# A streaming encoder step: cached keys handed over transposed, first stream loads asked for earlier, and the expert loop cut down to overflow rounds

### What is the reference?

```
...
h = rmsnorm(x, g_mix)
dq, dk, dv, gqkv, ga, gb, gz = jnp.split(h @ w_in, cuts, axis=-1)
...
# sampled streams: the cached keys and values stand before the new ones
k_all = jnp.concatenate([past_k.astype(dk.dtype), dk], axis=1).reshape(B, P + T, DA_HEADS, 2, DA_DH)
v_all = jnp.concatenate([past_v.astype(dv.dtype), dv], axis=1)
o_da = diff_attn_core(dq, k_all, v_all, P + jnp.arange(T), jnp.arange(P + T), lam)
...
o_g, s_new = gated_delta_rule(cq, ck, cv, g, beta, s_prev)
...
x = x + mix @ w_out
x = x + cross_attn(rmsnorm(x, g_cross), mem_k, mem_v, w_cq, w_co)
x = x + hier_moe(rmsnorm(x, g_ffn).reshape(B * T, D_MODEL), w_grp, b_grp, w_rt, b_rt,
                 w_gate, w_up, w_down).reshape(B, T, D_MODEL)
...
```

### Which lines change?

It has three parts. (1) The host hands over the cached keys of both attentions already transposed (`diff_keys`, `mem_keys`); a stream's key load is 8 KB for each partition, and the scores read the load's slot. The key transposes, their copies and their semaphores are gone; the cross attention's `X_STAGES` and the stage numbers change, while scores, weights, value product and the last transposes keep their places among the products. (2) `streams_sync` is split into a "first" and a "rest"; for the cross attention, "first" stands ahead of the wait for the prompt's attention. (3) `LOOP_AT` is 16: round 15 is written out, and the loop holds overflow rounds only, at least one. The gather for the loop's first round stands among the written-out rounds; each loop round's gather fetches the rows of the round after it, the last one those of a spare column. The order of SP's reads of register values at the end changes with it.

```diff
-LOOP_AT = NE // 2 - 1
+LOOP_AT = NE // 2
...
-        das_pe = steps("da_stream_pe", "f0 f1 f2 f3 sc pT pv oT")
-        das_dve = steps("da_stream_dve", "q f1 f3 sn mx mx2 mxm sum r c cm pT")
-        das_act = steps("da_stream_act", "f0 f2 p pn pv o")
+        das_pe = steps("da_stream_pe", "sc pT pv oT")
+        das_dve = steps("da_stream_dve", "q sn mx mx2 mxm sum r c cm pT")
+        das_act = steps("da_stream_act", "p pn pv o")
...
-        def streams_sync(sp, first_unit, ck, cvv, s_pe):
+        def streams_sync(sp, first_unit, ck, cvv, s_pe, part):
...
+                w = W[:, (first_unit + k) % 2, 0:4096]
+                keys = ck[b] if isinstance(b, int) else ck[bass.ds(b, 1)].rearrange("o p m -> (o p) m")
+                values = cvv[0][b] if isinstance(b, int) else cvv[0][bass.ds(b, 1)].rearrange("o t h c -> (o t) h c")
+                sp.dma_start(w[:, 0:2048], keys).then_inc(s_kv[k], 16)
+                n = values.shape[0] // P
+                sp.dma_start(w[:, 2048:4096].rearrange("p (m c) -> p m c", m=n),
+                             values.rearrange("(t p) h c -> p t (h c)", p=P)).then_inc(s_kv[k], 16)
+
+            if part == "first":
+                one(0, 0)
+                one(1, 1)
+                return
             with sp.Fori(1, NB // 2) as i:
...
-            if stage < 4:
-                f = stage
-                if f == 0:
-                    pe.wait_ge(s_kv[k], (b - k) * 16 + 32)
-                    pe.wait_ge(das_act["pv"], das_act.after(b - 1, "pv"))
...
-                for i in range(4):
-                    mm = nc.tensor.transpose(quarters(bank[6])[:, i, :], kk[:, i, f * P:(f + 1) * P], ident)
-                mm.then_inc(das_pe.step(f"f{f}"), 1)
-            elif stage == 4:
-                pe.wait_ge(das_dve["f3"], das_dve.after(b, "f3"))
-                pe.wait_ge(das_act["f2"], das_act.after(b, "f2"))
+            if stage == 4:
+                pe.wait_ge(s_kv[k], (b - k) * 16 + 32)
+                pe.wait_ge(das_dve["q"], das_dve.after(b, "q"))
                 pe.wait_ge(das_act["o"], das_act.after(b - 1, "o"))
...
-                    nc.tensor.matmul(bank[7][32 * h:32 * h + 32, :], s_q[:, h, :], kt[:, h, :], start=True, stop=True)
+                    nc.tensor.matmul(bank[7][32 * h:32 * h + 32, :], s_q[:, h, :], kk[:, h, :], start=True, stop=True)
...
-        X_STAGES = [[0, 1], [2, 3], [4], [], [5], [6], [7], []]
+        X_STAGES = [[], [], [0], [], [2], [4], [6], []]
...
-                    mm = nc.tensor.transpose(quarters(bank[6 + f % 2])[:, i, :], src, ident)
-                mm.then_inc(xs_pe.step(f"f{f}"), 1)
-            elif stage == 4:
-                pe.wait_ge(xs_dve["f3"], xs_dve.after(b, "f3"))
-                pe.wait_ge(xs_act["f2"], xs_act.after(b, "f2"))
+            if stage == 0:
+                pe.wait_ge(s_kv[k], (b - k) * 16 + 32 + 32 * (NB // 2))
+                pe.wait_ge(xs_dve["q"], xs_dve.after(b, "q"))
+                pe.wait_ge(xs_act["pv"], xs_act.after(b - 1, "pv"))
                 for c in range(2):
                     for h in range(H):
-                        mm = nc.tensor.matmul(bank[7][32 * h:32 * h + 32, 0:MEM], c_q[:, 2 * h + c, :], c_KT[:, 2 * h + c, :],
+                        mm = nc.tensor.matmul(bank[7][32 * h:32 * h + 32, 0:MEM], c_q[:, 2 * h + c, :], kk[:, 2 * h + c, :],
                                               start=c == 0, stop=c == 1, skip_group_check=True)
...
-        pair_all, token_all = us(NDUO), us(NDUO)
+        pair_all, token_all = us(NDUO), us(NDUO + 1)
...
+            nc.vector.tensor_copy(token_all[:, NDUO:], iota[:, 0:1]).then_inc(r_dve.step("spare"), 1)
...
-            ts(table_u[:, 0:1], n_rounds, float(NE // 2 - LOOP_AT), None, ALU.add).then_inc(r_dve.step("tabn"), 1)
+            ts(table_u[:, 0:1], n_rounds, 1.0, None, ALU.max).then_inc(r_dve.step("tabn"), 1)
...
             for q in range(LOOP_AT):
-                if q + 3 < LOOP_AT:
+                if q + 3 <= LOOP_AT:
                     pool.wait_ge(e_pe["tr1"], e_pe.after(q, "tr1"))
                     gather(q % 3, token_all[:, q + 3:q + 4])
...
                 pool.wait_ge(e_dve["cols"], e_dve.after(pool.snap(i - LOOP_AT), "cols"))
+                pool.wait_ge(e_pe["tr1"], e_pe.after(i, "tr1"))
                 gather(LR, token_col)
...
                 dve.wait_ge(s_y[LK], stores_before(LOOP_AT, i))
-                dve.wait_ge(s_xg[LR], gathers(LOOP_AT, i - 1))
-                nc.vector.tensor_copy(token_col, token_all[:, bass.ds(i, 1)])
+                dve.wait_ge(s_xg[LR], gathers(LOOP_AT, i))
+                nc.vector.tensor_copy(token_col, token_all[:, bass.ds(i + 1, 1)])
...
             for t in range(NT):
                 sp.wait_ge(f2_dve["y"], f2_dve.after(t, "y"))
+                if t == 0:
+                    sp.wait_ge(s_xg[LR], gathered)
...
-            streams_sync(sp, UNIT["da0"], a["cache_diff_k"], a["cache_diff_v"], das_pe)
+            streams_sync(sp, UNIT["da0"], a["diff_keys"], a["cache_diff_v"], das_pe, "first")
+            streams_sync(sp, UNIT["da0"], a["diff_keys"], a["cache_diff_v"], das_pe, "rest")
...
+            streams_sync(sp, UNIT["x0"], a["mem_keys"], a["cache_mem_v"], xs_pe, "first")
             sp.wait_ge(x_dve["o1"], x_dve.after(NTP - 1, "o1"))
             sp.wait_ge(x_pe["pv1"], x_pe.after(NTP - 1, "pv1"))
             sp.wait_ge(s_out, n_out[0])
             sp.dma_start(conv[:, 0:4096].rearrange("p (c n) -> p c n", n=512), w_co[:, :, cols(1)]).then_inc(s_co[1], 16)
-            streams_sync(sp, UNIT["x0"], a["cache_mem_k"], a["cache_mem_v"], xs_pe)
+            streams_sync(sp, UNIT["x0"], a["mem_keys"], a["cache_mem_v"], xs_pe, "rest")
...
+    keys = arrays.pop("cache_diff_k")[0]
+    arrays["diff_keys"] = _np.ascontiguousarray(keys.transpose(0, 3, 2, 1)).reshape(NB, P, H * keys.shape[1])
+    keys = arrays.pop("cache_mem_k")[0]
+    keys = keys.reshape(NB, MEM, H, 2, P).transpose(0, 4, 2, 3, 1)
+    arrays["mem_keys"] = _np.ascontiguousarray(keys).reshape(NB, P, 2 * H * MEM)
```

More of the change, by code:

```diff
@@ L945, in das_pe_stage @@
                 mm.then_inc(das_pe.step("pv"), 1)
-            else:
+            elif stage == 7:
                 pe.wait_ge(das_act["pv"], das_act.after(b, "pv"))
@@ L950, in das_act_stage @@
         def das_act_stage(act, b, stage):
-            if stage in (0, 2):
-                act.wait_ge(das_pe[f"f{stage}"], das_pe.after(b, f"f{stage}"))
-                nc.scalar.copy(s_KT[:, 512 * stage:512 * stage + 512], bank[6][:, :]).then_inc(das_act.step(f"f{stage}"), 1)
-            elif stage == 4:
+            if stage == 4:
                 act.wait_ge(das_dve["mxm"], das_dve.after(b, "mxm"))
@@ L972, in das_dve_stage @@
                 nc.vector.tensor_copy(s_q[64:128, 0:4, 16:32], sq_[64:128, :, bass.ds(b * TB, TB)]).then_inc(das_dve.step("q"), 1)
-            elif stage in (1, 3):
-                dve.wait_ge(das_pe[f"f{stage}"], das_pe.after(b, f"f{stage}"))
-                nc.vector.tensor_copy(s_KT[:, 512 * stage:512 * stage + 512], bank[6][:, :]).then_inc(das_dve.step(f"f{stage}"), 1)
             elif stage == 4:
@@ L1710, in xs_pe_stage @@
                 mm.then_inc(xs_pe.step("pT"), 1)
-            elif stage == 6:
+            elif stage == 4:
                 pe.wait_ge(xs_dve["pT"], xs_dve.after(b, "pT"))
@@ L1717, in xs_pe_stage @@
                 mm.then_inc(xs_pe.step("pv"), 1)
-            else:
+            elif stage == 6:
                 pe.wait_ge(xs_act["pv"], xs_act.after(b, "pv"))
@@ L1724, in xs_act_stage @@
         def xs_act_stage(act, b, stage):
-            if stage in (0, 2):
-                act.wait_ge(xs_pe[f"f{stage}"], xs_pe.after(b, f"f{stage}"))
-                nc.scalar.copy(c_KT[:, 2 * stage:2 * stage + 2, :],
-                               bank[6][:, :].rearrange("p (c m) -> p c m", c=2)).then_inc(xs_act.step(f"f{stage}"), 1)
-            elif stage == 4:
+            if stage == 0:
                 act.wait_ge(xs_dve["mx"], xs_dve.after(b, "mx"))
                 nc.scalar.activation(c_P, bank[7][:, 0:MEM], ACT.Exp, bias=c_mx, accum_out=c_sum).then_inc(xs_act.step("p"), 1)
-            elif stage == 6:
+            elif stage == 4:
                 act.wait_ge(xs_pe["pv"], xs_pe.after(b, "pv"))
                 nc.scalar.copy(c_o, bank[7][:, 0:MEM]).then_inc(xs_act.step("pv"), 1)
-            elif stage == 7:
+            elif stage == 6:
                 act.wait_ge(xs_pe["oT"], xs_pe.after(b, "oT"))
@@ L1819, in build_encoder_step @@
                       "A0 lg gmax gs ge4 gsum gtop gq gq2 gidx msk0 msk1 ml m1 d1 q1 q1b i1 oh1 ml2 m2 d2 q2 q2b i2 oh2 "
-                      "dm A one pos cnt capq nover ends starts over own far slotv s1a s1 s2a s2 past duo spot as id0 id "
+                      "dm A one spare pos cnt capq nover ends starts over own far slotv s1a s1 s2a s2 past duo spot as id0 id "
                       "e0 e1 pf p1 p2 p3 p4 token pu cmp blk min tab0 tab cmp2 nr tabn w0 w1a w1 w2")
```

(6 more changed lines are left out.)

49 lines of the change are left out of this document (9 added, 40 removed).

### What does the profiler show before the change?

One profiled execution on the slowest core, in us unless ns is written; L12 is line 12 of the kernel. 1 busy time (PEld: TensorE's weight loads), 2 busy tenths in 40 slices (PEclk: granted clock), 3 DMA queues, 4 the chain that ended last, 5 costly groups with the idle time before them and its releaser, 6 DMA issues.

```text
span 1347.7 us, 13887 instructions
## 1 busy us (share of the span) xinstructions
PE 1112.0 (83%) x5446; PEld 633.5 (47%) x5446; DVE 415.8 (31%) x859; ACT 271.3 (20%) x559; POOL 148.8 (11%) x175
## 2 busy tenths in 40 slices
PE   5999999996888778999799998699938978878440
PEld 3544555543677666666354558344423422222110
DVE  2001232323664756534421013133352111111105
ACT  2000366634332323210200003122100100000001
POOL 1000355501010100100200000000101111100003
PEclk9999999997998989999899998799968988889765
DMA  9211013101113211500644200653695999999346
GB/s 261 63 63 62 1 63 141 63 0 68 63 64 109 73 67 62 157 0 0 217 181 155 100 0 1 249 187 125 251 387 223 427 423 428 424 426 426 157 199 265
DMA packets 76099, 223.54 MB, mean 166 GB/s; under 512 B 18011, under 2 KB 27099, under 8 KB 67214
## 3 DMA queue, kind: packets, MB, share of 16 engines
q1 hardware_dynamic: 70388, 202.19, 39.4%
q0 software_dynamic: 5616, 20.45, 3.8%
q10 hardware_dynamic: 42, 0.17, 0.1%
HBM read 201.39 MB, written 21.40 MB: 165 GB/s over the span
## 4 chain that ended last, share of the span: by engine, by line
PE 58%; issue 17%; DMA 14%; DVE 7%; ACT 2%; POOL 1%; SPq 1%; POOLq 0%; DVEq 0%; ACTq 0%
PE bank L427 18%; PE bank L423 15%; DMA sb_ew2b<-w_expert 10%; PE bank L2149 5%; PE bank L1086 3%; PE bank L2173 2%; DMA sb_xg<-h_rows,sb_small 1%; PE bank L1626 1%; PE bank L1696 1%; DMA pair_rows<-sb_yb,sb_small 1%; PE bank L2136 1%; DMA sb_W<-cache_mem_v 1%; PE bank L733 1%; PE bank L1091 1%; PE bank L753 1%
## 5 line engine op out<-in xcount | busy, mean ns | idle before, releaser
L427 PE MATMUL bank<-sb_W,sb_act_a 128*128 128x512 f32 x480 | 218.5, 602 | 1.7 <-issue 1.0
L423 PE MATMUL bank<-sb_act_a,sb_W 128*128 128x512 f32 (+1 forms) x768 | 214.7, 438 | 1.3 <-DVE sb_act_a L355 1.3
L423 PEld LDWEIGHTS bank<-sb_act_a,sb_W 128*128 128x128 f32 x768 | 116.6, 192 | 93.8 <-issue 92.0
L427 PEld LDWEIGHTS bank<-sb_W,sb_act_a 128*128 128x128 f32 x480 | 88.5, 193 | 101.0 <-issue 99.4
L1086 PE MATMUL bank<-sb_x 128*128 128x128 f32 x512 | 69.5, 287 | 9.7 <-DVE sb_x L1475 6.2
L1086 PEld LDWEIGHTS bank<-sb_x 128*128 128x128 f32 x512 | 62.9, 197 | 16.4 <-DVE sb_x L1475 6.6
L2149 PE MATMUL bank<-sb_ew0a,sb_xgT 128*64 128x512 f32 x112 | 59.2, 689 | 9.4 <-DMA sb_ew0b<-w_expert 9.3
L2149 PE MATMUL bank<-sb_ew0b,sb_xgT 128*64 128x512 f32 x112 | 59.2, 689 | 0.0
L2234 DVE TENSOR_TENSOR sb_hid<-bank,sb_sg 128x256 f32<-128x256 f32 x17 | 7.2, 425 | 162.7 <-ACT sb_sg L2198 162.7
L427 PE MATMUL bank<-sb_W 128*128 128x512 f32 x128 | 56.0, 593 | 1.4 <-DVE sb_W L355 1.4
L2198 ACT ACTIVATE sb_sg<-bank 128x256 f32<-128x256 f32 x17 | 6.5, 385 | 245.2 <-PE bank L2149 245.2
(11 more groups left out here) (411 smaller groups left out, 1702.1 us busy)
## 6 DMA issues: line engine op xcount, KB each, us to landing
sb_W<-w_in SPq DMA_DIRECT2D x7, 2048.0 KB, 8.3
sb_ew0a<-w_expert SPq DMA_DIRECT2D x7, 2048.0 KB, 27.4
sb_ew0b<-w_expert SPq DMA_DIRECT2D x7, 2048.0 KB, 31.7
sb_ew1a<-w_expert SPq DMA_DIRECT2D x5, 2048.0 KB, 31.2
sb_ew1b<-w_expert SPq DMA_DIRECT2D x5, 2048.0 KB, 35.7
sb_ew2a<-w_expert SPq DMA_DIRECT2D x5, 2048.0 KB, 32.1
sb_ew2b<-w_expert SPq DMA_DIRECT2D x5, 2048.0 KB, 34.5
sb_W<-cache_diff_k SPq DMA_DIRECT2D x8, 1024.0 KB, 5.3
```

Source lines behind the costliest of these rows:

```text
L423: mm = nc.tensor.matmul(out[:, 0:cols.stop - cols.start], slot(unit)[:, c, m * P:(m + 1) * P], src[:, c, cols], start=c == 0, stop=c == KC ...
L427: mm = nc.tensor.matmul(out[:, :], src[:, c, ja * P:(ja + 1) * P], w, start=c == 0, stop=c == KC - 1)
```

### What were the times without the change?

| | |
|---|---|
| median of 3 runs | 1347.88 us (1343.88 to 1351.48) |
| the profiled execution | 1349.51 us, span of its instructions 1347.7 us |
| PE busy | 1112.0 us, 83% of the span |
| DVE, ACT, POOL busy | 415.8, 271.3, 148.8 us |
| mean granted TensorE clock | 0.919 of full |
| read and written | 223.54 MB, 166 GB/s over the span |
| chain that ended last | PE 58%, issue 17%, DMA 14%, DVE 7% |

### What was predicted before the run?

Bounds taken: DeltaNet stage by waits for DVE, ACT and POOL, projection by full PE, expert rounds by weight transfers, then idle loop waits. Terms -28.5 (projection), -28.9 (expert loop), +3 (clock) sum to -54.4: 1293.5 us, range 1282 to 1306.

### Faster or slower?

New time over old: 0.9551, so faster.

The changed kernel takes 1287.49 us (median of 4 runs, 1284.62 to 1288.36); the kernel before, beside it, 1346.93 us. The ratio is 0.9551 with a 95% interval of [0.9533, 0.9568]. Forecast was 1293.5 us, with a range of 1282 to 1306. The profiled execution took 1287.07 us against 1349.51.

A forecast was written before the change was run, and what follows sets the result against it.

The forecast's parts named there:

- DeltaNet stage: Four prompt tiles: without the differential attention's key transposes the clock rises later, falls more; 0 to 12.7 us lost, 3 taken.
- First loads: Opening of the cross attention's output projection: earlier stream loads remove the load wait and slow clock after it, -14.4 us.
- Memory keys: Cross attention's output projection, PE full: removed key transposes save their own time, 1.76 us per stream, 14.1 us in all.
- query copy: Cross attention's output projection: next to be late, yet hidden by leading products; without that cover under 1 us per job.
- Expert loop: Last expert rounds no longer wait for rows and weights; rounds priced at 17.12 twice, 16.22 twice: -28.9 us, bounds 27.1 to 33.8.
- two DVE results named as signs: DeltaNet tiles: longer waits for L1417 and L1473, tiles as long as before or one to four us longer, would show it right.
- A: DeltaNet stage: the clock does not care for the removed transposes, so that part costs 0; 1290.5 us, chance 0.22.
- C: DeltaNet stage: clock falls in the later half of all four tiles and at their starts, for longer; 1316 us, chance 0.13.
- F: DeltaNet stage runs almost wholly at 1.2 GHz, making the kernel slower than before; at most 1386 us, chance 0.03.
- B: DeltaNet stage gains the 14 us of PE that its 128 removed transposes took; 1276 us, chance 0.07.
- D: Expert loop: the loop round still waits, SP asking a full 14.25 us too late; 1308 us, chance 0.06.
- E: Projection opening: the load stall only moves to the third stream, 11.6 us back; 1305 us, chance 0.04.

The follow-up runs named there:

- loop_only: Kernel before with the expert part of the change alone (sixteen rounds written out, loop for overflow only): 1319.46 us, ratio 0.9787.
- mem_keys_only: Kernel before with the cross attention's memory keys handed over transposed and nothing else: 1331.92 us, ratio 0.9879.
- late_rows: Changed kernel with the loop's first-round rows asked for behind the last written-out scatter: 1301.56 us, ratio 0.9649 to the kernel before.
- transposes_back: Changed kernel with sixteen key transposes per stream back on PE in the DeltaNet stage, without copies: 1292.81 us, ratio 0.9598 to the kernel before.
- fill_waits: Changed kernel with unread identity transposes in most PE waits of the DeltaNet tiles, starts included: 1280.05 us, ratio 0.9496 to the kernel before.
- diff_keys_only: Kernel before with the differential attention's keys handed over transposed and nothing else: 1348.52 us, ratio 1.0015.
- fill_transposes: Changed kernel with 32 unread identity transposes at the starts of DeltaNet tiles 1 to 3: 1290.81 us, ratio 0.9589 to the kernel before.
- fill_products: Changed kernel with 14 unread identity products at the starts of DeltaNet tiles 1 to 3: 1293.32 us, ratio 0.9584 to the kernel before.

### Why was the prediction right, point by point?

The two large terms, the projection and the expert rounds, came out by the mechanisms named and nearly in size. The small term, the DeltaNet stage, failed, and most of the miss lies there.

- *First loads*: forecast -14.4 us, alone -14.3 in its stage. The wait and the slow clock behind it went together.
- *Memory keys*: forecast -14.1, alone -15.4, of which 1.8 is the shorter load wait that exists only without the first part; both parts together -27.9 against -28.5. The query copy, named as late next, cost nothing: the period is 9.80 us against 9.74 expected.
- *Expert loop*: forecast -28.9, alone -28.8, in the whole change -30.6. The mechanism held (the last round waits neither for its rows nor for its weights), the price of a round did not, and that the sum came out so close is not shown to be more than luck. The 17.12 us were read as a round with a gather in the stream, but the last such gather of the kernel before was issued at 1186.52 and landed 16.5 us later, so the round from 1202.37 to 1219.49 had hardly any of it. The last four distances came as 19.9, 14.6, 17.4 and 15.3 us, in loop_only as 17.2, 18.8, 13.0 and 18.1. They add up to 67.1 and 67.0 us where 66.7 were forecast; what sets the single distances is not shown.
- *DeltaNet stage*: this is the term that was off, and in its sign: +3 forecast, -2.5 between the two profiles, -1.5 between the means of all profiles with either code, neither clear of a scatter of 5 us. The step that failed is the sentence that took only losses as possible ("So 0 to 12.7"). The first half of it held: the sixteen records at the tile starts take 3.5 us instead of 2.7 in the mean, about the 1.0 us per tile that was forecast, and PE's waits for the two DVE results named as signs grew (13.5 to 15.5 us and 12.9 to 14.6 us in the stage). But the long falls later in the tile were counted as something that more tiles could only catch. They move from tile to tile with either code: one or two per profile with the code of before, none in four of the five profiles with the code of after, and four in the fifth. Whether the transposes also kept them going stays open. Timed alone this part is worth +2.0 us with an interval of -0.7 to +4.6; the runs don't settle its size or its sign, only that it is small against the other two.
- *The rest of the miss*: the span came out 8.1 us below the forecast of 1293.3, the median 6.0 below that of 1293.5. Of the 8.1, 5.5 are the DeltaNet term, 1.7 the expert rounds, 1.5 the routing and 0.7 what follows the last scatter; 1.3 go the other way, ahead of the DeltaNet stage and around the projection. The 1.5 us in the routing went with a clock that stayed at 1.00 in the ten us behind the projection stage (940 to 950 us; 0.83 from 970 to 980 before), but they can't be put down to the change: the same stretch takes 41.8 to 42.3 us in seven of the kernels here and 43.4 to 43.8 in six, with the parts of the change in either group (mem_keys_only 41.83, loop_only 43.43, late_rows 43.64).
- *The bounds*: they were added up wrongly. A tail of 27.1, a projection of 26 and a clock of 12.7 give 1307.5 us, not 1303, and that is above the range; the tail at its best alone gives 1288.6, not 1287.
- *Rivals*: A, C and F rest on the clock. A's time (1290.5) was the nearest, but its reason is refuted by transposes_back and fill_waits. C and F are out: they ask for a stage longer by 25 us and more, and every profile of the code of after lies between 216.2 and 220.9 us. B is out: 14 us of transposes gone, 2.5 us gained in the stage between the two profiles, and in the time of diff_keys_only at most 0.7. D and E are out by the waits above.

### What carries over to other kernels?

Price the same instruction by the place it stands in: sixteen transposes per stream cost their full 1.7 us where PE was full, and about nothing where PE waited for others behind them. A round that asks for its inputs only when its predecessor is done pays the transfer, and it pays for each input that comes late by itself. In a stage of short products between waits, the activity of PE is a resource: fill the waits, the short ones too, and see whether the scatter goes, before judging what a removed instruction was worth.

### What did the hardware show unexpectedly?

Waits of 0.75 and 0.95 us between busy stretches went with a fall of the clock to 0.50 in tile 1 of fill_transposes and with none in its tiles 2 and 3; with most waits of the tiles filled it stayed at 1.00 for the whole of tiles 1 to 3. The same code lands in different patterns of long falls from run to run (215.2 to 220.2 us for one stage), and most of the scatter in time vanished with the idle stretches: 1.5 us over five runs, where the changed kernel beside it had 6.3. Transposes alone, put into the waits, held the clock. Whether products hold it better is not settled: fill_transposes and fill_products have the same time within their scatter, and single profiles of 211.8 and 220.7 us for the stage.
